# MoE stage: one block for expert loop, overflow and combine; result rows gathered before the overflow count is looked at; the gate row multiplied on GpSimd at the store

**Profile.** One profiled execution on the slowest core, in us unless ns is written; L12 is line 12 of the kernel. 1 busy time (PEld: TensorE's weight loads), 2 busy tenths in 40 slices (PEclk: granted clock), 3 DMA queues, 4 the chain that ended last, 5 costly groups with the idle time before them and its releaser, 6 DMA issues. The chain is left out here.

```text
span 3464.2 us, 40180 instructions
## 1 busy us (share of the span) xinstructions
PE 3262.5 (94%) x15436; PEld 2606.2 (75%) x15436; DVE 2042.3 (59%) x2662; ACT 1439.7 (42%) x1946; POOL 155.1 (4%) x189
## 2 busy tenths in 40 slices
PE   7999998999999999998999989888999789999995
PEld 6888775788878888766888878546688668877884
DVE  5555326455445554345555354564898768868986
ACT  4222225322222322334322232363688646637884
POOL 0000000000000000000000000341100100001000
PEclk9999999999999999999999989899999899999997
DMA  5332221333223332350333232300899621129995
GB/s 201 128 145 102 97 87 37 128 146 146 109 91 146 127 127 73 121 135 37 146 146 145 79 119 72 80 1 25 349 420 415 277 94 61 61 75 396 416 414 201
DMA packets 100136, 534.87 MB, mean 154 GB/s; under 512 B 21953, under 2 KB 22849, under 8 KB 51601
## 3 DMA queue, kind: packets, MB, share of 16 engines
q1 hardware_dynamic: 88752, 491.94, 37.7%
q0 software_dynamic: 6624, 24.12, 1.8%
q10 hardware_dynamic: 4608, 16.78, 1.2%
HBM read 509.64 MB, written 32.07 MB: 156 GB/s over the span
## 5 line engine op out<-in xcount | busy, mean ns | idle before, releaser
L453 ACT ACTIVATE ffn_silu_gate<-ffn_gate_up 128x512 f32<-128x512 f32 x88 | 52.7, 599 | 971.1 <-PE ffn_gate_up L117 971.1
L515 DVE TENSOR_TENSOR ffn_product<-ffn_silu_gate,ffn_gate_up 128x512 f32<-128x512 f32 x88 | 60.5, 688 | 564.0 <-ACT ffn_silu_gate L453 564.0
L2636 DVE TENSOR_TENSOR moe_low<-moe_raw,moe_high 128x2048 fp32r<-128x2048 f32 x144 | 326.6, 2286 | 30.8 <-ACT moe_high L2553 30.7
L539 DVE SCALAR_TENSOR_TENSOR x_tok<-ffn_down,x_tok 128x512 f32<-128x512 f32 x352 | 233.4, 687 | 87.2 <-PE ffn_down L117 85.8
L115 PE MATMUL ffn_down<-ffn_down_high,ffn_hid_high 128*128 128x512 f32 x704 | 283.0, 402 | 0.5 <-DVE x_tok L539 0.5
L116 PE MATMUL ffn_down<-ffn_down_low,ffn_hid_high 128*128 128x512 f32 x704 | 281.4, 400 | 0.0
L117 PE MATMUL ffn_down<-ffn_down_high,ffn_hid_low 128*128 128x512 f32 x704 | 281.1, 399 | 0.0
L115 PE MATMUL ffn_gate_up<-ffn_h_high,w 128*128 128x512 f32 x704 | 280.6, 399 | 0.0
L116 PE MATMUL ffn_gate_up<-ffn_h_low,w 128*128 128x512 f32 x704 | 278.9, 396 | 0.0
L117 PE MATMUL ffn_gate_up<-ffn_h_high,w 128*128 128x512 f32 x704 | 278.5, 396 | 0.0
L2553 ACT ACTIVATE moe_high<-moe_raw 128x2048 fp32r<-128x2048 f32 x144 | 274.2, 1917 | 9.7 <-PE moe_bank L117 9.7
(11 more groups left out here) (612 smaller groups left out, 7152.7 us busy)
## 6 DMA issues: line engine op xcount, KB each, us to landing
moe_raw<-in_moe_w SPq DMA_DIRECT2D x192, 1024.0 KB, 8.0
ffn_raw_gate_up<-in_ffn_gate_up SPq DMA_DIRECT2D x85, 1024.0 KB, 5.6
ffn_ada_w<-in_ada_w SPq DMA_DIRECT2D x32, 1536.0 KB, 7.2
ffn_raw_down<-in_ffn_down SPq DMA_DIRECT2D x88, 512.0 KB, 3.4
mixer_w_raw<-in_mix_w SPq DMA_DIRECT2D x22, 1024.0 KB, 5.2
hgrn_w_raw<-in_hgrn_w SPq DMA_DIRECT2D x19, 1024.0 KB, 5.2
moe_y<-moe_y ACTq DMA_DIRECT2D x32, 512.0 KB, 9.4
nsa_w_raw<-in_nsa_w SPq DMA_DIRECT2D x13, 1024.0 KB, 6.3
```

Of the source, the lines that this page charges most:

```text
L453: act.activation(silu_gate[slot][:, :], gate_up_ps[2 * slot][:, :], ACT.Silu).then_inc(silu_done, 1)
L515: dve.tensor_tensor(product[slot][:, :], silu_gate[slot][:, :], gate_up_ps[2 * slot + 1][:, :], ALU.mult)\
L539: dve.scalar_tensor_tensor(out=xs, in0=down_ps[o % 4][:, :], scalar=0.5, in1=xs, op0=ALU.mult, op1=ALU.add).then_inc(x_added, 1)
L2636: dve.tensor_tensor(low[n % SPLITS][:, :, :], raw[n % RAWS][:, :, :], high[n % SPLITS][:, :, :].bitcast(FP32), ALU.subtract)\
```

**Timings so far.**

| what | us |
|---|---|
| median of 3 runs | 3457.28 (3457.25 to 3466.43) |
| profiled execution, its own time | 3466.36 |
| its span | 3464.2 |
| last store of `y` in the second MoE, issue to landing | 2.6 |
| ScalarE L2900, weight times a gathered tile | 1.15 |
| VectorE L2911, the two rows added | 1.28 |
| VectorE L2916, times the gate row | 1.23 |
| VectorE L2918, added to x | 1.23 |
| small operations of VectorE from L2771 to L2783, second MoE | 3423.21 to 3425.60 |

**Reference program.**

```python
def hier_moe(h, ...):                       # 16 experts in 4 groups, 2 per token
    expert, weight = route(tok)             # both experts lie in the group with the best score
    buf_t = tokens sorted by expert, padded to blocks of 128 rows
    yb = (silu(xb @ w1[e]) * (xb @ w3[e])) @ w2[e]    # w1, w3: 1024x512; w2: 512x1024
    out = zeros.at[buf_t].add(yb * weight)            # each token: weighted sum of two rows
...
y = hier_moe(h, ...)
x = x + gate[:, None, :] * y                          # gate: one row of 1024
```

**Patch.** The three blocks become one. GpSimd sends its 16 gathers of result rows (eight in each MoE) when the stores of `y` have landed and the slots are known, and only then looks at the overflow count; if there is overflow, they are sent again. The count and the weights have semaphores of their own. GpSimd multiplies `y` of experts 0 to 14 in place by the gate row before it is stored; ScalarE issues that store later, at the first gate chunk two experts on. `y` of the last expert is taken out of PSUM by VectorE, with the gate row in the same operation. The combine has no gate multiplication any more.

```diff
+        def fetch_pairs(pool, signals):
+            for t in range(TT):
+                for a in range(2):
+                    pool.indirect_dma_start(pair[t][:, a, :], None, dram["moe_y"],
+                                            bass.IndirectOffsetOnAxis(slot_i[:, a * TT + t:a * TT + t + 1], 0)).then_inc(signals[t], 16)
...
             def store_y(e):
-                act.wait_ge(y_taken, 2 * e + 2)
+                if e < NE - 1:
+                    act.wait_ge(y_gated, e + 1)
+                else:
+                    act.wait_ge(last_taken, 2)
                 act.dma_start(dram["moe_y"][P * e:P * e + P, :], y[e % 2][:, :]).then_inc(y_stored[e % 2], 16)
...
-                if (kind, i) == ("u", 1) and e > 0:
-                    store_y(e - 1)
-                if n > 0 and chunks[n - 1][0] == "d":
+                if (kind, i) == ("g", 0) and e > 1:
+                    store_y(e - 2)
+                if (kind, e, i) == ("d", NE - 1, 1):
+                    store_y(NE - 2)
+                if n > 0 and chunks[n - 1][0] == "d" and chunks[n - 1][1] < NE - 1:
                     take_y(chunks[n - 1][1], chunks[n - 1][2])
...
-            take_y(NE - 1, 1)
             store_y(NE - 1)
+            overflow_scalar(act)
+            combine_scalar(act)
...
+            def multiply_gate(e):
+                pool.wait_ge(y_taken, 2 * e + 2)
+                pool.tensor_tensor(y[e % 2][:, :], y[e % 2][:, :], gate_row[:, :], ALU.mult).then_inc(y_gated, 1)
...
+                if e == 3:
+                    pool.wait_ge(gate_loaded, 16)
+                if e >= 3:
+                    multiply_gate(e - 3)
+            multiply_gate(NE - 3)
+            multiply_gate(NE - 2)
+            pool.wait_ge(chip.rows_zeroed, 16)
+            pool.wait_ge(slots_ready, 1)
+            for i in range(2):
+                pool.wait_ge(y_stored[i], 16 * (NE // 2))
+            fetch_pairs(pool, fetched)
+            overflow_gpsimd(pool)
...
+            def take_last_y(half):
+                dve.wait_ge(chunk_used, at["d", NE - 1, half] + 1)
+                dve.wait_ge(y_stored[1], 16 * (NE // 2 - 1))
+                dve.tensor_tensor(y[1][:, 512 * half:512 * half + 512], ps[2 + half][:, :], gate_row[:, 512 * half:512 * half + 512],
+                                  ALU.mult).then_inc(last_taken, 1)
...
             dve.tensor_copy(slot_i[:, :], slot_of[:, :, :].rearrange("p a t -> p (a t)")).then_inc(slots_ready, 1)
+            dve.wait_ge(gate_loaded, 16)
+            take_last_y(0)
+            take_last_y(1)
...
-        block = s.block("overflow")
...
-        block = s.block("combine")
...
-                if t == 0:
-                    dve.wait_ge(gate_loaded, 16)
-                dve.tensor_tensor(pair[t][:, 1, :], pair[t][:, 1, :], gate_row[:, :], ALU.mult).then_inc(gated, 1)
-                dve.wait_ge(gated, t + 1)
                 dve.tensor_tensor(chip.x[:, t, :], chip.x[:, t, :], pair[t][:, 1, :], ALU.add).then_inc(x_added, 1)
```

More of the change, by code:

```diff
@@ L2428, in moe @@
         hidT_high_ready, hidT_ready, y_taken = s.sem("hidT_high_ready"), s.sem("hidT_ready"), s.sem("y_taken")
+        y_gated, last_taken = s.sem("y_gated"), s.sem("last_taken")
+        fetched, fetched_again = [s.sem(f"fetched{t}") for t in range(TT)], s.sem("fetched_again")
+        pair = [raw[t][:, :, :].rearrange("p (a k) f -> p a (k f)", a=2) for t in range(TT)]
+        over_ready, weight_ready = s.sem("over_ready"), s.sem("weight_ready")
         block = s.block()
+        def fetch_pairs(pool, signals):
[3 more added lines that the diff above has]
+                                            bass.IndirectOffsetOnAxis(slot_i[:, a * TT + t:a * TT + t + 1], 0)).then_inc(signals[t], 16)
         def turn_x(pe, e):
@@ L2449, in turn_hid @@
             last.then_inc(hid_turned, 1)
+        w_arrived, xe_arrived, over_turned, over_xT, over_up = [
+            s.sem("over_" + what) for what in ("w_arrived", "xe_arrived", "turned", "xT", "up")]
+        over_equal, over_in_done, over_in_ready, over_moved = [s.sem("over_" + what) for what in ("equal", "in_done", "in_ready", "moved")]
+        over_silu, over_hid, over_hid_turned, over_hidT, over_down, over_y, block_gone = [
+            s.sem("over_" + what) for what in ("silu", "hid", "hid_turned", "hidT", "down", "y", "block_gone")]
@@ new lines, in moe, with if_overflow, overflow_sync @@
+        equal = y[1][:, :].rearrange("p (i n) -> p i n", n=P)
+        flat = raw[6][:, :, :].rearrange("p k f -> p (k f)")
+        over_xT_all, over_hidT_all = flat[:, 0:DM].rearrange("p (k n) -> p k n", k=KT), flat[:, DM:DM + FF].rearrange("p (f n) -> p f n", f=4)
+        def if_overflow(eng):
+            eng.wait_ge(over_ready, 1)
+            count = eng.value_load(over_count_i[0:1, 0:1], min_val=0, max_val=NOV)
+            return eng.If(count > 0)
+        def overflow_sync(sp):
+            with if_overflow(sp):
+                sp.wait_ge(w_ready, N if next_chunk is None else N + 1)
+                for t in range(TT):
+                    sp.wait_ge(fetched[t], 32)
+                sp.sem_inc(block_gone, 16)
+                with sp.Fori(0, NOV) as j:
+                    sp.wait_ge(block_gone, 16 * (j + 1))
+                    e = sp.value_load(over_expert_i[0:1, bass.ds(j, 1)], min_val=0, max_val=2 * NE - 1)
+                    for c in range(6):
+                        sp.dma_start(raw[c][:, :, :].rearrange("p k f -> p (k f)"), dram["moe_w"][bass.ds(e, 1), c][0])\
+                            .then_inc(w_arrived, 16)
+                    sp.wait_ge(over_y, 2 * (j + 1))
+                    sp.dma_start(dram["moe_y"][bass.ds(j * P + NE * P, P), :], y[0][:, :]).then_inc(block_gone, 16)
+                sp.wait_ge(block_gone, 16 * (NOV + 1))
@@ new lines, in overflow_tensor @@
+        def overflow_tensor(pe):
+            with if_overflow(pe):
+                with pe.Fori(0, NOV) as j:
+                    pe.wait_ge(over_equal, j + 1)
+                    for i in range(2 * TT):
+                        last = pe.matmul(ps[7][:, 0:1], equal[:, i, :], token_no[:, i % TT:i % TT + 1], start=(i == 0), stop=(i == 2 * TT - 1))
+                    last.then_inc(over_in_done, 1)
+                    pe.wait_ge(xe_arrived, 16 * (j + 1))
+                    for k in range(KT):
+                        last = pe.transpose(ps[4 + k // 4][:, (k % 4) * P:(k % 4 + 1) * P], xe[0][:, k * P:(k + 1) * P], chip.ident[:, :])
+                    last.then_inc(over_turned, 1)
+                    pe.wait_ge(w_arrived, 96 * (j + 1))
+                    pe.wait_ge(over_xT, 2 * (j + 1))
+                    for m in range(2):
+                        for k in range(KT):
+                            last = pe.matmul(ps[m][:, :], over_xT_all[:, k, :], raw[4 * m + k // 4][:, k % 4, :], start=(k == 0), stop=(k == KT - 1))
+                        last.then_inc(over_up, 1)
+                    pe.wait_ge(over_hid, j + 1)
+                    for f in range(4):
+                        last = pe.transpose(ps[6][:, f * P:(f + 1) * P], hid[:, f * P:(f + 1) * P], chip.ident[:, :])
+                    last.then_inc(over_hid_turned, 1)
+                    pe.wait_ge(over_hidT, j + 1)
+                    for half in range(2):
+                        for f in range(4):
+                            last = pe.matmul(ps[2 + half][:, :], over_hidT_all[:, f, :], raw[2 + half][:, f, :], start=(f == 0), stop=(f == 3))
+                        last.then_inc(over_down, 1)
@@ new lines, in overflow_scalar @@
+        def overflow_scalar(act):
+            act.wait_ge(y_stored[0], 16 * (NE // 2))
+            with if_overflow(act):
+                with act.Fori(0, NOV) as j:
+                    act.wait_ge(over_turned, j + 1)
+                    for half in range(2):
+                        act.activation(flat[:, 512 * half:512 * half + 512], ps[4 + half][:, :], ACT.Copy).then_inc(over_xT, 1)
+                    act.wait_ge(over_up, 2 * j + 1)
+                    act.activation(silu_gate[:, :], ps[0][:, :], ACT.Silu).then_inc(over_silu, 1)
+                    act.wait_ge(over_hid_turned, j + 1)
+                    act.activation(flat[:, DM:DM + FF], ps[6][:, :], ACT.Copy).then_inc(over_hidT, 1)
+                act.wait_ge(fetched_again, 32 * TT)
@@ new lines, in overflow_vector @@
+        def overflow_vector(dve):
+            dve.wait_ge(y_stored[1], 16 * (NE // 2))
+            with if_overflow(dve):
+                with dve.Fori(0, NOV) as j:
+                    dve.tensor_tensor(equal, slot_no.unsqueeze(1).broadcast_to([P, 2 * TT, P]),
+                                      over_slot[:, :].unsqueeze(2).broadcast_to([P, 2 * TT, P]), ALU.is_equal).then_inc(over_equal, 1)
+                    dve.wait_ge(over_in_done, j + 1)
+                    dve.tensor_copy(token_in[:, 0:1], ps[7][:, 0:1]).then_inc(over_in_ready, 1)
```

(94 more changed lines are left out.)

**Outcome.** Change in run time: -0.18%.

The changed kernel takes 3455.99 us in the median of 20 runs (3447.79 to 3462.26), the kernel before 3461.05 in 20 runs beside them (3457.24 to 3466.99). The ratio is 0.9982, with a 95% interval of 0.9975 to 0.9989: 6.2 us faster, 3.8 to 8.7 (the two medians lie 5.1 apart, the means 6.3). That is within 0.3%. The three runs that were known beforehand had their median at 3457.28, the third lowest of the 20.

What follows compares the result with a forecast made beforehand. TensorE was taken to pace the expert loops, and the chain of last store, gathers and combine the two tails. 2 x 1.7 + 3.5 + 4.7 = 11.6 us less, with 0.5 us as loop cost, gave 3446.3 us, range 3443 to 3457.

Steps and rivals of the forecast that it cites:

- the start of the gathers: Tails of both MoEs: first gather right behind the last store's landing, 1.8 us earlier, less 0.1 for VectorE's take; 2 x 1.7.
- the combine of the second and the first MoE: Without the gate on VectorE, the last tile's arrival sets the end: 3.5 us less in the second MoE, 4.7 in the first.
- the cost of the multiplications: Expert loops: 30 GpSimd multiplications of about 2.1 us, one per expert of 17.7 us; 0.5 us in all.
- The rival named: Expert loops: GpSimd blocks VectorE's splits, TensorE waits about 1 us in each of 30 experts, 3476 us; slower by over 0.3%: 0.11.
- The level that the sum started from: Time of the kernel before from which the forecast's savings were taken: 3457.3 us.

**Why the prediction was wrong.**

The forecast was 3446.3 us, some 11 less than 3457.3: 2 x 1.7 for the start of the gathers, 3.5 and 4.7 for the combine of the second and the first MoE, and 0.5 taken off for the multiplications. Measured was 6.2 less (3.8 to 8.7). The combine came out as forecast in sum. Two terms were mis-sized: the start of the gathers (2.5 us in the trace, not 3.4) and, above all, the cost of the multiplications (1.7 us in the trace, not 0.5). Their collision with VectorE's weight splits had been named as a danger, but stood in the sum with next to nothing.

**The main cause of the outcome.** The combine is no longer paced by three operations of VectorE on each tile. It takes 18.81 and 18.90 us from the first gather to the last x, instead of 22.97 and 22.89: 8.15 us in two MoEs. The first gather starts 3.47 and 3.45 us after the last y instead of 4.87 and 4.57: 2.5 us. Each part shows alone as well: with the gate moved and the three blocks kept the combine took 18.66 and 18.79 us, and with one block and the gate multiplication left in the combine it stayed at 22.87 and 23.02, while the first gather came after 3.47 and 3.43. Against these 10.7 us stands one multiplication of GpSimd in each MoE, that of expert 14. It runs into VectorE's last weight split, which takes 3.98 us instead of 2.29, so that TensorE waits 1.67 us instead of 0.83 for the last hidden rows (the product of the gate and up results, which the down matmuls need). With that one multiplication left out, the gate row missing from one expert's y, both loops were back at their length before the change (263.67 and 263.65 us from the first hidden rows to the last, against 264.53 and 264.50 in the changed kernel and 263.67 and 263.66 before), and the kernel was 9.0 us faster than before and not 6.2, and 3.3 us (0.9 to 5.7) faster than the changed one.

**Step: without the gate the arrival of the last tile sets the end of the combine, 3.5 and 4.7 us earlier.** Right in mechanism: ScalarE waited 0.34 us for the last tile's data in both MoEs, and the last x was done 3.7 us after it started on it. The two sizes were 3.99 us for the 3.5 of the second MoE and 4.16 for the 4.7 of the first, as the last tile did not start at the same distance from the first gather as before (15.19 us against 15.75, and 15.08 against 14.60). That they add up to 8.15 against 8.2 is in part luck.

**Step: the first gather starts right behind the landing of the last store, 1.8 us earlier, less 0.1 for VectorE's take.** Right in mechanism, too large: 1.40 and 1.12 us. The landing came after 2.62 us as read, but GpSimd took another 0.8 us from there to its gather. The chain of waits of the kernel before had shown 0.60 us in which GpSimd waited for nothing visible ahead of the first gather; the sum left that out. One block with the gate left in the combine gave the same 1.40 and 1.14 in its trace, and 4.5 us (1.4 to 7.6) in its time. VectorE's take costs 0.1 us where it is free. In the first MoE it also has a split for the next stage and 16 small operations to do before; with all GpSimd multiplications left out and TensorE at its high level, the last y was done 0.57 us later there than before the change.

**Step: 2.1 us each for the multiplications, 0.5 us in all as their cost.** This is the step that failed: 1.7 us by the trace. The size of one multiplication was not far off (2.41 us in the median); the 0.5 us had no row behind it. The cost was taken from the room that a whole expert has, 17.7 us, and the wait that it makes has one place: the last expert. In all other experts the split behind a multiplication takes 2.8 to 2.9 us and makes the hidden rows 0.53 us later, they are still there before TensorE needs them, and the trace has no wait. Inside the loop VectorE is taking the next expert's rows out of PSUM when a multiplication starts (1.28 us from 2489.34, the multiplication from 2489.84). At the last expert there are no next rows; the multiplication starts inside a split, ends inside the time of the next, and what TensorE needs next is the product right behind that one. The price is 0.85 us in each MoE, 1.7 in all by the trace.

**The rival named: GpSimd keeps VectorE's splits from running beside it.** The mechanism was there, in each expert: a split that started inside a multiplication ended 2.15 us after the multiplication did, nearly the 2.29 us of a whole split. Its price, a wait of 1 us in each of 30 experts, was wrong: TensorE's waits for it stayed at one per MoE. The Trainium skill states this rule, in "SBUF — State Buffer", section "Who interferes with whom": a VectorE instruction with two inputs in SBUF and a GpSimd instruction that reads SBUF share one read interface, and the second to issue is blocked until the first is done. The trace agrees, in both orders: 3.60 us for a multiplication that started inside a split, 3.99 for the split behind it. Two VectorE operations that read PSUM and one SBUF tensor kept their 1.28 us for both beside a multiplication.

**What is left.** The tails and the wait add up to 10.7 - 1.7 = 9.0 us, the measured gain is 6.2 with an interval up to 8.7. The missing 3 us are not pinned down. That the 28 other multiplications cost them is not what the traces show: the loops have the same length to 0.02 us with them and without. But with all of them left out the mean was 3.2 us lower than with only expert 14's left out (6.5 lower to no difference), so the times leave it open. The other candidate is TensorE's low level (1.2 GHz). In the last down chunks it costs 1.4 to 2.6 us where it occurs. It was absent in all four tails of two kernels whose waits were filled with matmuls; but the fillers themselves cost 1.54 us per MoE in one and 0.9 in the other, so their times can't confirm the price. At the start of the second MoE, whose code the change doesn't touch, the profile of the changed kernel has 35.42 us at a granted clock of 0.90, and before it was 31.73 at 0.96: in this pair of profiles, whose spans differ by 6.8 us, these 3.7 us alone are more than what is missing. Of such starts, 4 of 12 were slow in the profiles of kernels with one block (64 small matmuls in 8.60 to 10.31 us, not 7.41) and none of 4 with three blocks. That is too few to tell whether the change makes them more frequent; one profile for each kernel does not say how often the low level falls in the others' runs.

**The level that the sum started from.** The time of the kernel before had been taken too low: three runs had given 3457.28, twenty gave 3461.05. Had the gain of 11 us been right, the time would have been about 3450 and not 3446.3; the other 6 us to the measured 3455.99 are the forecast of the change. That 3455.99 still lies in the forecast range of 3443 to 3457 says little for the sum, as the range reached almost up to no gain at all.

**The two parts are not independent.** The gate moved alone, with the three blocks kept, gained only 3.1 us (0.3 to 6.2). In its trace the first gather came 5.27 and 5.51 us after the last y instead of 4.87 and 4.57: VectorE's take of the last y pushes its small operations behind it, and by the order of the rows the change of blocks had to wait for them. In one block the gathers wait for the store only, and the small operations run beside it (3.47 and 3.45 us). The difference is 1.3 us, too little for the times to show.

**What to carry to other kernels.**

Work put on GpSimd beside a busy VectorE should be priced at the place where it collides with the operation that the critical engine waits for next, not by its average: here 28 of 30 multiplications caused no wait of TensorE in the trace, and two cost 0.85 us each, at the end of a loop where the order of things is another than inside it. Opening a block closes the one before it on all engines, so work moved to the end of one engine's list can take back some of what was gained elsewhere (with the gate moved alone the gathers came 0.4 and 0.9 us later). And a forecast of some 10 us in 3460 needs more than three runs of the kernel before.

**What the runs showed of the hardware.**

- A GpSimd product of two SBUF tensors of 128x1024 took 2.41 us, and 3.60 when a VectorE split of 128x2048 was running at its start; the split took 2.29 us alone, 2.80 to 2.88 behind a multiplication in the loops and 3.98 and 3.99 at the last experts. The Trainium skill ("GPSIMD Engine Reference", "Elementwise — side-by-side cycle accounting") gives 4497 ns for 2048 elements; half of it, 2.25 us, is an estimate from that page, and the 2.41 measured here is near it.
- GpSimd's gathers of expert rows took 2.63 us on average instead of 1.73 with the multiplications ahead of them in the queue. In both kernels 28 of the 30 started while a VectorE split was running and ended 0.80 to 1.02 us after that split did; the two that started beside none took 0.93 and 0.94 us. So a gather, too, stood behind the split, longer in the changed kernel, where the split itself had been held back. TensorE had no wait for them there.
- From the landing of a store to the start of a GpSimd gather that waits for it: 0.8 us.
- Parts of the program that are the same in all eight profiles ended 11.7 us apart: the first MoE began between 2424.30 and 2436.04 us. The mean granted clock was 0.966 to 0.970. So two profiles are compared stage by stage, not by their spans.
